# Converting weight panels up to one panel behind what the step has opened, instead of what the next step will have opened

## The chip, the cores and the metric

The program runs on one NeuronCore of one Trainium2 chip. The metric is the time of one execution on the device in microseconds (us). The kernel before took 3412.99 us (median of three runs, 3412.64 to 3414.56).

Five engines matter. PE (TensorE) does matrix products. DVE (VectorE), ACT (ScalarE) and POOL (GpSimd) work on vectors. SP (SyncE) issues the transfers from the memory outside the core. Each engine runs its own instructions in the order in which they stand in its program, and waits on semaphores where it needs a result of another.

## The reference

Two transformer blocks stand one after the other, on one sequence of 512 tokens with 1024 channels, all in float32. Cut to its large pieces:

```python
def first_block(x, mem, positions, ...):
    x = x + 0.5 * (silu(rms(x) @ wg1) * (rms(x) @ wu1)) @ wd1          # FFN, 1024 -> 2816 -> 1024
    h = rms(x)
    rq, rk, rv, rg, dq, dk, dv, mq, gates = split(h @ w_in)
    ret_out  = (rms(retention(rot(rq), rot(rk), rv)) * silu(rg)) @ ret_w_o          # 4 heads
    p        = softmax(masked scores of rms + rope of dq, dk)          # 8 heads, two maps each
    diff_out = rms((p[0] - lam * p[1]) @ dv) @ diff_w_o
    mem_out  = softmax_attention(rms(mq), keys and values of mem) @ mem_w_o
    g = sigmoid(gates + b_gate)
    x = x + (g[0] * ret_out + g[1] * diff_out + g[2] * mem_out) @ w_out
    x = x + 0.5 * (silu(rms(x) @ wg2) * (rms(x) @ wu2)) @ wd2          # FFN again
    return rms(x)

def second_block(x, p, ...):
    for layer in range(2):
        # layer 0: gated delta rule and mLSTM, 4 heads each; layer 1: sliding-window attention
        x = x + rms(mixer(rms(x)))
        x = x + rms(square(relu(rms(x) @ w_up)) @ w_down)              # 1024 -> 4096 -> 1024
        x = x + sigmoid(x @ w_ple_gate) * (p[layer] @ w_ple)
    return x
```

## The kernel before

**Layout.** Activations stay on the chip, turned: channels lie on the 128 partitions, the 512 tokens along the free axis. `HH`/`HL` hold the normed input of a product as a high and a low part, `AH`/`AL` the same of an intermediate (the FFN's hidden rows, an attention's output). A product by weights is made of three passes for each 128x128 block of weights (`mm3`, recorded as L480): high activation by high weight, low activation by high weight, high activation by low weight. So a block costs three matmuls of 128x512.

**Panels.** The weights come as 1002 panels of four blocks each (128x512, 256 KB). A panel passes through four hands. SP issues its transfer into `RAW`, a ring of 4 (`RR`), which may be refilled when the low part of the panel four before has been made. ACT copies it to `WH`, rounded. POOL computes `WL` = `RAW` - `WH`. PE uses both. `WH` and `WL` are rings of 6 (`RS`). ACT may overwrite an entry of the ring when PE has used the panel six before; the program learns this from a signal `panel_used` on the first matmul of the panel after it (L485). PE waits for `panel_hi` ahead of a panel's first matmul and for `panel_lo` ahead of its third.

**Steps.** `PLAN` is a list of 1332 steps, such as one column group of an FFN or one head's scores. Each engine walks through the whole list and does its own part of every step. While PE's program is written, `started` collects how many panels have been opened at each step's start; `started[s]` is that number ahead of step s, `started[s + 1]` the number behind it. Ahead of its own part of step s, ACT (L1825 to L1831) and POOL (L2207 to L2212) convert panels as far as `starts(s)` says (L1786 to L1792). SP issues transfers as far as a like limit (L2331), and after it the few other loads of the step (positions, the constants of the decay, the memory, `p`).

**Steps that the text speaks of.** `f_up` (first block's two FFNs) computes one row group of the gate and of the up product, 16 blocks, so 4 panels; its tail is a chain of short operations: DVE scales the up product (`TMP<-PS,RBT`) and multiplies it by the gate (`TMP<-TMP`), ACT makes the high part (`AH<-TMP`) and POOL the low part (`AL<-TMP,AH`). Of the 44 `f_up` steps 38 open 4 panels, two open 2 and four (at the start, where blocks were opened by `f_open`) none. `u` (54 steps, 2 panels) is the second block's FFN up. In the differential attention `d_q`, `d_v` and `g` open 2 panels each and `r_out` one; in `d_v` POOL also raises the heads' variances to the power -1/2 (`SM<-SM,VC` 128x16), in `r_out` it adds a gated product to `ACC`, and in `d_rope` it multiplies by the rope table (`TMP<-AR,TAB`). `c` and `f` are the projections and the norms of the delta rule; `mq` and `nqm` those of the memory attention; `e` the last product of each layer of the second block.

ACT's operations other than panels are recorded at L1805, those of POOL at L2189 and DVE's at L1082, L1085 and L1088, as helpers issue them; the names of the tiles tell them apart.

Of the kernel before, what the change touches and what calls it, by code (L numbers as in the profile page):

```python
# [19 lines left out]
RS = 6  # L20
# [113 lines left out]
class Marks:  # L134
# [20 lines left out]
    def at(self, name, *i):  # L155
        if not self.known:
            return self.sem("any"), 1
        part, count = self.known[name, *i]
        return self.sem(part), count
# [202 lines left out]
def program(nc, x_in, mem_in, p_in, pos1, pos2, lam_in, vec_in, cst_in, dm_in, wst, out, total, dry=False):  # L362
    blocks = []
    with ExitStack() as ctx:
# [83 lines left out]
        started = []  # L448
# [1336 lines left out]

        def starts(s):  # L1786


            n = -(-len(blocks) // PT)
            if PLAN[s][:2] == ("f_open", 0):  # L1790
                return min(PLAN[s][2] + 3, RS)
            return min(n, started[s + 1] - 1 + RS)  # L1792


        def scalar(e):
# [23 lines left out]
            for s, (kind, *i) in enumerate(PLAN):  # L1819
# [5 lines left out]
                while panels < starts(s):  # L1825
                    p = panels
                    e.wait_ge(*at(f"raw{p % RR}", p))
                    if p >= RS:
                        e.wait_ge(*at("panel_used", p - RS))
                    act(WH[:, p % RS, :], RAW[:, p % RR, :], ACT.Copy).then_inc(*up("panel_hi", p))  # L1830
                    panels += 1  # L1831
# [352 lines left out]
        def gpsimd(e):  # L2184
# [21 lines left out]
            for s, (kind, *i) in enumerate(PLAN):  # L2206
                while panels < starts(s):  # L2207
                    p = panels
                    h = WH[:, p % RS, :]
                    e.wait_ge(*at("panel_hi", p))  # L2210
                    tt(WL[:, p % RS, :], RAW[:, p % RR, :], f32(h), SUB).then_inc(*up("panel_lo", p))
                    panels += 1  # L2212
# [96 lines left out]
        def sync(e):  # L2309
            def land(name, *i):  # L2310
                return marks.up("dma", name, *i, by=16)

            xv = x_in.rearrange("(k p) t -> p k t", p=128)
            ov = out.rearrange("(k p) t -> p k t", p=128)
            n = -(-len(blocks) // PT)
            panels = 0

            def panel(p):
                if p >= RR:
                    e.wait_ge(*at("panel_lo", p - RR))  # L2320
                e.dma_start(RAW[:, p % RR, :], wst[p]).then_inc(*land(f"raw{p % RR}", p))

            e.dma_start(VC[:, :], vec_in).then_inc(*land("vec"))
            for k in range(8):
                e.dma_start(x(k), xv[:, k, :]).then_inc(*land(f"x{k}"))
                if k < 4:
                    panel(k)
                    panels += 1
            e.dma_start(CST[:, :], cst_in).then_inc(*land("cst"))
            for s, (kind, *i) in enumerate(PLAN):  # L2330
                while panels < min(n, started[s + 1] + RS + 2):  # L2331
                    panel(panels)
                    panels += 1
                if kind == "f_up" and i[3] == 2:
                    f = i[0]
                    if f:
                        e.wait_ge(*at("mm", "ms", 3, 3))
                    e.dma_start(ar(0).bitcast(I32), (pos1, pos2)[f]).then_inc(*land("pos", f))
                    if f == 0:
                        e.dma_start(ar(4)[:, 0:256], lam_in).then_inc(*land("lamq"))  # L2340
                        e.dma_start(DM, dm_in).then_inc(*land("dm"))
                elif kind == "mload":
                    e.wait_ge(*at("mm", "d_turn", 7, 3))
                    e.dma_start(memv, mem_in.rearrange("(k p) t -> p k t", p=128)).then_inc(*land("memx"))
                elif kind == "ple":
                    l, t = i
                    pv = p_in[l].rearrange("(k p) t -> p k t", p=128)
                    if t == 0:
                        e.wait_ge(*(at("mm", "fac", ("nqk", 3)) if l == 0 else at("s_roped", 7)))
                    else:  # L2350
                        e.wait_ge(*at("u_lo", l, 31))
                    for k in range(2):
                        e.dma_start(tmp(2 + k), pv[:, k, :]).then_inc(*land(f"p{k}", l, t))
                elif kind == "e" and i[0] == 1:
                    m = i[1]
                    e.wait_ge(*at("x_ple", 1, m))
                    e.dma_start(ov[:, m, :], x(m)).then_inc(*land("out", m))
            e.wait_ge(*at("out", 7))
# [4 lines left out]
        block.scalar(scalar)  # L2363
        block.gpsimd(gpsimd)
        block.sync(sync)
        assert dry or marks.value == KNOWN
        if dry:
# [62 lines left out]
```

## Time and profile before

| | |
|---|---|
| median of three runs | 3412.99 us |
| the profiled execution | 3414.56 us, of which its span 3412.8 us |
| mean granted clock of PE | 0.971 |
| PE busy | 3244.6 us (95% of the span) |
| POOL busy | 1742.6 us, of it 1304.0 us making `WL` |
| ACT busy | 1244.5 us, of it 619.3 us making `WH` |
| DVE busy | 1213.6 us |
| PE's waits for `WH` and for `WL` | 8.1 us (2 waits) and 2.8 us (6 waits) |

All rows are of the one profiled execution; 1.76 us of its time lie outside the span. A row of the timeline gives the start in us from the span's start, the time of the instruction (or, with a count, of the run of like instructions), the engine, the line, the operation, what it writes and reads, and in brackets how long the engine had been idle ahead of it and what released it. Matmuls overlap: a matmul of 128x512 is recorded with 0.39 us, and the next one starts 0.22 to 0.23 us after it. The granted clock is the share of PE's full speed; 1.00 stands for 2.4 GHz and the lower level for 1.2 GHz.

### The profile page before, as it was taken

Reading aid. Unit: us, or ns where it says so; the run is one execution under the profiler, and the core shown is the slowest. Engines: PE = TensorE matmul, PEld = TensorE weight load, DVE = VectorE, ACT = ScalarE, POOL = GpSimd, SP = SyncE. Lnnn points to the kernel's source line nnn. Section 1 sums busy time; section 2 is a strip of 40 time slices with the busy share of each in tenths; the row PEclk is TensorE's granted clock in tenths of the full one; section 3 lists DMA queues with packets and bytes.
Section 4 is the critical chain, followed back from the end, with each engine's and each line's share of the span. In section 5 each row is a group of like instructions: output and inputs, shape, how many; then the busy total and the mean of one; then the engine's idle time right before and its main releaser. Section 6 shows DMA issues by size and latency. Waiting matters only on the chain.

```text
span 3412.8 us, 40113 instructions
## 1 busy us (share of the span) xinstructions
PE 3244.6 (95%) x15078; PEld 2639.1 (77%) x15078; DVE 1213.6 (36%) x2152; ACT 1244.5 (36%) x2229; POOL 1742.6 (51%) x1347
## 2 busy tenths in 40 slices
PE   8999999999988999999999898999999887899998
PEld 7888778887776688788888687877888665778886
DVE  4312322214544434233224755514111456241124
ACT  4333333333444435343224323334333344443333
POOL 6555655455453465455556213246555551475563
PEclk9999999999998999999999899999999998999999
DMA  4333222232221233223333102122333220223332
GB/s 158 99 96 97 87 79 78 75 88 63 62 62 50 62 99 105 87 88 101 99 98 94 50 28 59 38 68 78 98 97 96 71 73 28 62 87 96 96 105 71
DMA packets 149839, 275.58 MB, mean 81 GB/s; under 512 B 16528, under 2 KB 17808, under 8 KB 149520
## 3 DMA queue, kind: packets, MB, share of 16 engines
q1 hardware_dynamic: 149648, 273.02, 27.1%
q8 instruction: 122, 2.00, 0.2%
q14 instruction: 69, 0.57, 0.1%
HBM read 270.86 MB, written 2.10 MB: 80 GB/s over the span
## 4 chain that ended last, share of the span: by engine, by line
PE 84%; DVE 8%; POOL 3%; issue 2%; ACT 2%; DMA 0%; SPq 0%; DVEq 0%; ACTq 0%; POOLq 0%
PE PS L480 82%; PE PS L547 2%; DVE AR L1082 1%; POOL WL L2189 1%; POOL SM L2189 1%; POOL TMP L2189 1%; DVE AR L1088 1%; DVE TMP L1082 1%; DVE AL L1082 1%; DVE HL L1088 1%; DVE TMP L1088 1%; ACT AR L1805 1%; DVE ACC L1088 1%; DVE X L1082 0%; ACT WH L1805 0%
## 5 line engine op out<-in xcount | busy, mean ns | idle before, releaser
L2189 POOL TENSOR_TENSOR WL<-RAW,WH 128x512 fp32r<-128x512 f32 x1002 | 1304.0, 1313 | 1093.3 <-ACT WH L1805 1092.4
L1805 ACT ACTIVATE WH<-RAW 128x512 fp32r<-128x512 f32 x1002 | 619.3, 627 | 1058.5 <-PE PS L480 1007.6
L480 PE MATMUL PS<-HH,WH 128*128 128x512 f32 x2296 | 915.9, 399 | 11.6 <-ACT WH L1805 8.1
L480 PE MATMUL PS<-HL,WH 128*128 128x512 f32 x2296 | 904.6, 394 | 7.7 <-DVE HL L1088 6.3
L480 PE MATMUL PS<-HH,WL 128*128 128x512 f32 x2296 | 903.6, 394 | 2.2 <-POOL WL L2189 2.2
L480 PE MATMUL PS<-AH,WH 128*128 128x512 f32 (+1 forms) x1504 | 588.2, 391 | 8.2 <-ACT AH L1805 7.3
L480 PE MATMUL PS<-AL,WH 128*128 128x512 f32 (+1 forms) x1504 | 585.6, 389 | 10.2 <-DVE AL L1082 10.1
L480 PE MATMUL PS<-AH,WL 128*128 128x512 f32 (+1 forms) x1504 | 583.7, 388 | 0.6 <-POOL WL L2189 0.6
L480 PEld LDWEIGHTS PS<-HH,WH 128*128 128x128 f32 x2296 | 436.7, 190 | 108.0 <-issue 10.4
L480 PEld LDWEIGHTS PS<-HL,WH 128*128 128x128 f32 x2296 | 436.6, 190 | 104.2 <-DVE HL L1088 12.1
L480 PEld LDWEIGHTS PS<-HH,WL 128*128 128x128 f32 x2296 | 436.1, 190 | 96.6 <-POOL WL L2189 4.2
L480 PEld LDWEIGHTS PS<-AL,WH 128*128 128x128 f32 x1504 | 286.1, 190 | 72.1 <-DVE AL L1082 15.7
L480 PEld LDWEIGHTS PS<-AH,WH 128*128 128x128 f32 x1504 | 286.1, 190 | 71.9 <-ACT AH L1805 7.4
L480 PEld LDWEIGHTS PS<-AH,WL 128*128 128x128 f32 x1504 | 286.1, 190 | 58.4 <-POOL WL L2189 1.5
L2189 POOL TENSOR_TENSOR AL<-TMP,AH 128x512 fp32r<-128x512 f32 x132 | 175.9, 1339 | 221.2 <-ACT AH L1805 220.5
L1082 DVE TENSOR_TENSOR TMP<-PS,RBT 128x512 f32<-128x512 f32 x141 | 96.7, 690 | 485.6 <-PE PS L480 483.5
L480 PE MATMUL PS<-AR 128*128 128x128 f32 (+8 forms) x1304 | 254.6, 377 | 15.4 <-DVE AR L1082 8.9
L480 PEld LDWEIGHTS PS<-AR 128*128 128x128 f32 (+2 forms) x1304 | 181.0, 202 | 78.9 <-issue 49.3
L1082 DVE TENSOR_TENSOR ACC<-ACC,PS 128x512 f32<-128x512 f32 x136 | 93.5, 688 | 273.0 <-PE PS L480 273.0
L2189 POOL TENSOR_TENSOR TMP<-TMP 128x512 f32<-128x512 f32 (+1 forms) x88 | 120.3, 1367 | 92.8 <-ACT TMP L1805 91.5
L2189 POOL TENSOR_TENSOR SM<-SM,VC 128x4 f32<-128x4 f32 (+3 forms) x47 | 67.3, 1432 | 183.6 <-DVE SM L1085 183.5
L1805 ACT ACTIVATE TMP<-TMP 128x512 f32<-128x512 f32 x132 | 82.7, 627 | 179.5 <-DVE TMP L1088 134.0
(208 smaller groups left out, 2604.6 us busy)
## 6 DMA issues: line engine op xcount, KB each, us to landing
RAW<-in_wst SPq DMA_DIRECT2D x1002, 256.0 KB, 2.6
X<-in_x SPq DMA_DIRECT2D x8, 256.0 KB, 5.6
TMP<-in_p SPq DMA_DIRECT2D x8, 256.0 KB, 3.1
out<-X SPq DMA_DIRECT2D x8, 256.0 KB, 2.0
AR<-in_dm SPq DMA_DIRECT2D x1, 1024.0 KB, 6.4
AR<-in_mem SPq DMA_DIRECT2D x1, 1024.0 KB, 5.9
CST<-in_cst SPq DMA_DIRECT2D x1, 964.0 KB, 7.8
AR<-in_pos SPq DMA_DIRECT2D x2, 256.0 KB, 3.0
```

Of the source, the lines that this page charges most:

```text
L480: return e.matmul(o, l, r, start=a, stop=z, skip_group_check=True)
L547: z = e.transpose(quarter(o, t), src(t), ident)
L1082: return e.tensor_tensor(o, a, b, op)
L1088: return e.scalar_tensor_tensor(out=o, in0=a, scalar=s, in1=b, op0=op0, op1=op1)
L1805: return e.activation(o, a, f, **kw)
L2189: return e.tensor_tensor(o, a, b, op)
```

## The change

Two limits use the panels opened ahead of a step where they used those opened behind it. ACT and POOL take `starts(s)` from `started[s] - 1 + RS`, and SP its limit from `started[s] + RS + 2`. The rings keep their sizes, and nothing is computed otherwise.

```diff
@@ -1785,11 +1785,10 @@
 
         def starts(s):
 
-
             n = -(-len(blocks) // PT)
             if PLAN[s][:2] == ("f_open", 0):
                 return min(PLAN[s][2] + 3, RS)
-            return min(n, started[s + 1] - 1 + RS)
+            return min(n, started[s] - 1 + RS)
 
 
         def scalar(e):
@@ -2328,7 +2327,7 @@
                     panels += 1
             e.dma_start(CST[:, :], cst_in).then_inc(*land("cst"))
             for s, (kind, *i) in enumerate(PLAN):
-                while panels < min(n, started[s + 1] + RS + 2):
+                while panels < min(n, started[s] + RS + 2):
                     panel(panels)
                     panels += 1
                 if kind == "f_up" and i[3] == 2:
```

A step that opens n panels so has n panels fewer converted ahead of its own operations on ACT and POOL; they follow behind these, ahead of the next step's. PE's and DVE's programs are the same as before, instruction by instruction. Two places show the move.

**ACT, first FFN, its first `f_up` steps.** `TMP<-TMP` is the gate's silu and `AH<-TMP` the high part of the hidden row of one step; `WH<-RAW` is a panel, and the name of the semaphore tells which of the four `RAW` entries it is read from. Before:

```order
L1805 ACTIVATE TMP<-TMP 128x512 [waits dve_gate]
L1805 ACTIVATE AH<-TMP 128x512 [waits dve_act]
L1805 ACTIVATE WH<-RAW 128x512 [waits pe_panel,dma_raw3]
L1805 ACTIVATE WH<-RAW 128x512 [waits pe_panel,dma_raw0]
L1805 ACTIVATE TMP<-TMP 128x512 [waits dve_gate]
L1805 ACTIVATE AH<-TMP 128x512 [waits dve_act]
L1805 ACTIVATE WH<-RAW 128x512 [waits pe_panel,dma_raw1]
L1805 ACTIVATE WH<-RAW 128x512 [waits pe_panel,dma_raw2]
L1805 ACTIVATE WH<-RAW 128x512 [waits pe_panel,dma_raw3]
L1805 ACTIVATE WH<-RAW 128x512 [waits pe_panel,dma_raw0]
L1805 ACTIVATE TMP<-TMP 128x512 [waits dve_gate]
L1805 ACTIVATE AH<-TMP 128x512 [waits dve_act]
```

The same steps now (the helper's line number is one lower, as the change takes a line away):

```order
L1804 ACTIVATE TMP<-TMP 128x512 [waits dve_gate]
L1804 ACTIVATE AH<-TMP 128x512 [waits dve_act]
L1804 ACTIVATE TMP<-TMP 128x512 [waits dve_gate]
L1804 ACTIVATE AH<-TMP 128x512 [waits dve_act]
L1804 ACTIVATE WH<-RAW 128x512 [waits pe_panel,dma_raw3]
L1804 ACTIVATE WH<-RAW 128x512 [waits pe_panel,dma_raw0]
L1804 ACTIVATE TMP<-TMP 128x512 [waits dve_gate]
L1804 ACTIVATE AH<-TMP 128x512 [waits dve_act]
L1804 ACTIVATE WH<-RAW 128x512 [waits pe_panel,dma_raw1]
L1804 ACTIVATE WH<-RAW 128x512 [waits pe_panel,dma_raw2]
L1804 ACTIVATE WH<-RAW 128x512 [waits pe_panel,dma_raw3]
L1804 ACTIVATE WH<-RAW 128x512 [waits pe_panel,dma_raw0]
```

The two panels that stood ahead of the third silu now stand behind the third `AH`, and the four that stood ahead of the fourth stand behind the fourth `AH`. From there on each group of four panels comes one step later than before, so that the group behind a step's `AH` is the one that stood behind the `AH` of the step ahead of it.

**POOL, differential attention, third head.** `SM<-SM,VC 128x16` is the power in `d_v`, `ACC<-ACC,TMP` the gated addition in `r_out`, `TMP<-AR,TAB` the rope's products. Before:

```order
L2189 TENSOR_TENSOR AL<-TMP,AH 128x512 [waits act_do]
L2189 TENSOR_TENSOR WL<-RAW,WH 128x512 [waits act_panel] x2
L2189 TENSOR_TENSOR SM<-SM,VC 128x16 [waits dve_var]
L2189 TENSOR_TENSOR WL<-RAW,WH 128x512 [waits act_panel] x3
L2189 TENSOR_TENSOR ACC<-ACC,TMP 128x512 [waits dve_r,act_sigmoid]
L2189 TENSOR_TENSOR TMP<-AR,TAB 128x512 [waits pe_mm,dve_d] x2
L2189 TENSOR_TENSOR WL<-RAW,WH 128x512 [waits act_panel] x3
```

Now:

```order
L2188 TENSOR_TENSOR AL<-TMP,AH 128x512 [waits act_do]
L2188 TENSOR_TENSOR SM<-SM,VC 128x16 [waits dve_var]
L2188 TENSOR_TENSOR WL<-RAW,WH 128x512 [waits act_panel] x4
L2188 TENSOR_TENSOR ACC<-ACC,TMP 128x512 [waits dve_r,act_sigmoid]
L2188 TENSOR_TENSOR WL<-RAW,WH 128x512 [waits act_panel]
L2188 TENSOR_TENSOR TMP<-AR,TAB 128x512 [waits pe_mm,dve_d] x2
L2188 TENSOR_TENSOR WL<-RAW,WH 128x512 [waits act_panel] x2
```

The two panels of `d_v` went behind the power, `r_out`'s one behind the gated addition, and one of those behind the rope moved on to a later step.

## Rows read from the trace of the kernel before

**Rows 1.** Page, busy time (part 1) and the chain of waits by engine (part 4).

```profile
PE 3244.6 (95%) x15078; PEld 2639.1 (77%) x15078; DVE 1213.6 (36%) x2152; ACT 1244.5 (36%) x2229; POOL 1742.6 (51%) x1347
...
PE 84%; DVE 8%; POOL 3%; issue 2%; ACT 2%; DMA 0%; SPq 0%; DVEq 0%; ACTq 0%; POOLq 0%
```

**Rows 2.** Page, costliest groups (busy, mean ns, idle before and its releaser): panels, PE's waits.

```profile
L2189 POOL TENSOR_TENSOR WL<-RAW,WH 128x512 fp32r<-128x512 f32 x1002 | 1304.0, 1313 | 1093.3 <-ACT WH L1805 1092.4
L1805 ACT ACTIVATE WH<-RAW 128x512 fp32r<-128x512 f32 x1002 | 619.3, 627 | 1058.5 <-PE PS L480 1007.6
L480 PE MATMUL PS<-HH,WH 128*128 128x512 f32 x2296 | 915.9, 399 | 11.6 <-ACT WH L1805 8.1
...
L480 PE MATMUL PS<-HH,WL 128*128 128x512 f32 x2296 | 903.6, 394 | 2.2 <-POOL WL L2189 2.2
```

**Rows 3.** Timeline of PE, first three panels behind the end of an `f_up` step.

```profile
190.48 0.39 PE L480 MATMUL PS<-HH,WH 128*128 128x512 f32 x1
...
193.20 0.39 PE L480 MATMUL PS<-HH,WH 128*128 128x512 f32 x1
...
193.65 0.39 PE L480 MATMUL PS<-HH,WL 128*128 128x512 f32 x1
```

**Rows 4.** Timeline of DVE, ACT and POOL behind that end.

```profile
190.75 0.69 DVE L1082 TENSOR_TENSOR TMP<-PS,RBT 128x512 f32<-128x512 f32 x1 [4.82 <-PE PS L480]
191.54 0.69 DVE L1082 TENSOR_TENSOR TMP<-TMP 128x512 f32<-128x512 f32 x1
...
192.27 0.63 ACT L1805 ACTIVATE AH<-TMP 128x512 fp32r<-128x512 f32 x1 [2.87 <-DVE TMP L1082]
192.81 0.62 ACT L1805 ACTIVATE WH<-RAW 128x512 fp32r<-128x512 f32 x1
...
192.98 1.29 POOL L2189 TENSOR_TENSOR AL<-TMP,AH 128x512 fp32r<-128x512 f32 x1 [2.74 <-ACT AH L1805]
194.23 2.54 POOL L2189 TENSOR_TENSOR WL<-RAW,WH 128x512 fp32r<-128x512 f32 x2
```

**Rows 5.** Timeline of PE, ACT and POOL where PE waited for a panel.

```profile
27.39 0.50 PE L480 MATMUL PS<-HH,WH 128*128 128x512 f32 x1 [0.72 <-ACT WH L1805]
...
29.12 0.63 PE L480 MATMUL PS<-HH,WL 128*128 128x512 f32 x1 [1.00 <-POOL WL L2189]
...
26.73 2.17 ACT L1805 ACTIVATE WH<-RAW 128x512 fp32r<-128x512 f32 x4
...
27.80 4.97 POOL L2189 TENSOR_TENSOR WL<-RAW,WH 128x512 fp32r<-128x512 f32 x4
```

**Rows 6.** Busy by windows (PE, PEld, DVE, ACT, POOL), then clock, DMA share, GB/s.

```profile
175.00:200.00 25.00, 25.00 (x112) 20.68 (x111) 4.21 (x7) 8.30 (x15) 14.20 (x13) 1.00 0.35 108
...
2125.00:2150.00 25.00, 23.38 (x142) 19.30 (x140) 19.52 (x31) 9.15 (x15) 8.58 (x7) 1.00 0.21 64
875.00:900.00 25.00, 20.56 (x81) 15.30 (x80) 14.45 (x29) 12.94 (x23) 11.92 (x9) 0.86 0.18 55
```

**Rows 7.** Timeline: DVE's small operations with POOL idle, and beside POOL's panels; the latter.

```profile
926.20 0.18 DVE L1082 TENSOR_TENSOR SM<-SM 128x16 f32<-128x16 f32 x1 [3.01 <-POOL SM L2189]
926.41 0.38 DVE L1088 SCALAR_TENSOR_TENSOR SM<-SM 128x16 f32<-128x16 f32 x2
...
2073.91 1.21 DVE L1082 TENSOR_TENSOR SM<-SM 128x8 f32<-128x8 f32 x1 [1.75 <-POOL SM L2189]
2075.16 1.39 DVE L1088 SCALAR_TENSOR_TENSOR SM<-SM 128x8 f32<-128x8 f32 x2
...
2073.84 2.48 POOL L2189 TENSOR_TENSOR WL<-RAW,WH 128x512 fp32r<-128x512 f32 x2
```

**Rows 8.** Timeline, third head: POOL from `r_out` to the rope, and PE's wait.

```profile
939.48 1.29 POOL L2189 TENSOR_TENSOR ACC<-ACC,TMP 128x512 f32<-128x512 f32 x1
940.72 2.54 POOL L2189 TENSOR_TENSOR TMP<-AR,TAB 128x512 f32<-128x512 f32 x2
...
946.93 0.65 PE L547 MATMUL PS<-CST,AR 128*128 128x128 f32 x4 [4.44 <-DVE AR L1088]
```

## The prediction

> **What bounds the kernel now.** I read the page's busy times first, then its chain of waits: PE is busy for 95% of the span and holds 84% of the chain [rows 1]. A step that moves instructions on ACT, POOL and SP alone can therefore win only from PE's waits, and loses wherever it makes PE wait. The costliest groups come next [rows 2]. A panel costs ACT 0.627 us and POOL 1.313 us. PE's matmuls by a high weight had idled 8.1 us in all for `WH`, those by a low weight 2.2 us for `WL`: panels are hardly ever late. ACT, ahead of its panels, had idled 1007.6 us for PE, which is the ring of 6: ACT makes the next panel as soon as PE leaves an entry. So the limit in `starts` does not slow the conversions over a stretch. It decides only on which side of a step's own operations they stand.
>
> The timeline of PE in an `f_up` stretch gives the pace [rows 3]: the first matmul of one panel starts at 190.48, of the next at 193.20, so a panel takes 2.72 us, its third matmul 0.45 us behind its first (193.65). POOL needs 1.25 us of it (two panels in 2.54 us [rows 4]). There is room for every panel, if it is begun in time.
>
> **What the change moves.** A step that opens n panels converts n fewer ahead of its own ACT and POOL operations. The old limit lets ACT stand, while such a step runs on PE, five panels beyond the step's last; the new one 5 - n, until ACT and POOL are through with the step's own operations. A step's own operations wait for the step's last matmul, mostly through DVE. So when PE ends the step it finds 1 panel ready for n = 4, 3 for n = 2, 4 for n = 1, where it found five or as many as the ring gave. The cover is 2.72, 8.16 or 10.88 us.
>
> SP's limit drops by the same n and still lies three panels beyond the conversions. SP is held by the `RAW` ring of 4 in any case, so only a few other loads go out one or two panels earlier: 0 us, with 0 to 1 for the whole edit. If its cover were gone a panel would come late by one transfer; no other row prices that.
>
> **Term 1, `f_up` with four panels: 38 steps.** The step of rows 3 and 4 ends on PE at 190.48. Its tail is DVE at 190.75 and 191.54, ACT's `AH` at 192.27, POOL's `AL` at 192.98 [rows 4]. Behind them stand an ACT `WH` at 192.81 and POOL's `WL` at 194.23. Today these are panels far ahead. After the change the same two places hold the second panel that PE needs. The first (opened at 190.48) is ready. The second:
> - `WH`: 192.81 + 0.62 = 193.43, wanted at 193.20. Late by 0.23.
> - `WL`: POOL is free of `AL` at 194.23 and the panel takes 1.25 to 1.27, so 195.50, wanted at 193.65. The third matmul is late by 1.85.
>
> At the start of the kernel PE had just such waits [rows 5]. ACT began four panels at 26.73, so the first was done about 27.3, and PE's matmul came at 27.39. POOL began four at 27.80 (4.97 us, 1.24 each), the first done at 29.04, and PE's third matmul came at 29.12: 0.08 behind it. It also shows that later panels do not stall PE again, as POOL makes one in 1.25 us and PE wants one in 2.72.
>
> So one step costs 1.85 + 0.1 to restart, plus something for the two matmuls that stand behind the short wait for `WH`; the two waits overlap, as both shift the same third matmul. I take 2.0 us, and 38 x 2.0 = 76 us. Low end: if the first displaced panel got in ahead of `AL` on POOL, PE would wait only for `WH` and one POOL operation, 0.23 + 1.25 = about 1.45 a step, 55 us. High end: the restart costs as much as it does at 0.50 instead of 0.39 us matmuls [rows 5, 3] and the tail of the next step comes later by another half panel, 2.6 a step, 100 us. Neither the chain nor PE's order holds anything that could fill the gap: the queue of PE stands behind that third matmul.
>
> The next step does not inherit the delay, because everything shifts with PE; the stall comes once in each step, every 10.88 + 2.0 us. Steps with n = 2 keep 8.16 us of cover against a delay of the first displaced `WL` of 195.50 - 190.48 = 5.02 us (a tail as in rows 4). So the 54 steps `u`, which have this tail, cost 0; so do `d`, `f_down` and `r_v`, with n = 1 or without own operations. If their tail grew by 3.1 us the cover would be gone, at 54 x the excess; no row suggests it.
>
> **Term 2, short chains in the mixers.** Here PE waits already, for chains through DVE and POOL, and not for panels. The third head's wait is 4.44 us at 946.93 [rows 8]. What counts is whether a panel conversion goes into such a chain or out of it.
> - Into it. In `d_v` two panels come from ahead of POOL's power to behind it, beside DVE's small operations on `SM`. Those take 0.18 and 0.38 (two) with POOL idle, and 1.21 and 1.39 (two) beside two panels of 2.48 us on POOL [rows 7]. That is 1.03 + 1.01 = 2.04 us a head. Seven heads: 14.3 us. By row, bounds are 0 (DVE gets in first) and 2.5 (it waits for the whole pair), a head.
> - Out of it. In `r_out` the gated addition no longer stands behind that step's panel; POOL does it while it waits for the panel, so the rope's product at 940.72 [rows 8] can begin 1.25 us earlier, in three heads: -3.8 us.
> - Twelve other places, where a power, a pair sum or a sigmoid on PE's path changes sides with one or two panels: the gates of the fourth and fifth head, one in the memory attention, four norms of the delta rule, two `to` to `ple` boundaries, two ends of `d`, and the stage `e`. Each can lose up to a pair (2.5 us) or nothing. I take 1.5 each, 18 us, since in most of them both panels come between.
>
> Sum of term 2: 14.3 - 3.8 + 18 = 28.5, with ends -21 (nothing lost, and 8 heads at 1.25 + 1.4 won) and +48 (7 x 2.5 + 12 x 2.5).
>
> The rows show operations with two `SM` operands held up beside POOL. The Trainium skill, "SBUF — State Buffer", section "SBUF: two separate sides", says that a GpSimd operation and a DVE operation with two SBUF inputs take the shared port pair as an exclusive lock, whole instruction by whole instruction. By that rule each displaced pair can block DVE; without it the seven heads would cost nothing. Rows 7 agree with it: 1.21 us is one panel's 1.24.
>
> **Sum.** 76 + 28.5 = 104.5 us. On the profiled execution: its span 3412.8 and the 1.8 us around it make 3414.6, plus 104.5 is 3519.1. That execution was 1.6 us above the median of 3412.99. I give 3518 us (+3.1%).
>
> **Rivals.**
> - A, the forecast: both terms, 3518.
> - B, PE's clock falls at the new stalls as well. In 875 to 900 one wait of 4.44 us (25 - 20.56) went with a clock of 0.86; in 2125 to 2150 one wait of 1.62 us left it at 1.00 [rows 6]. A stall of 2.0 lies much nearer to the second. If it fell: 0.86 is 7 us at 1.2 GHz out of 25, less the wait itself 2.6 us of matmuls at half speed, 1.3 us lost a stall, up to 3.5 if the wait lay outside. At 1.3: 38 x 1.3 = 49, so 3567.
> - C, the `f_up` stall doesn't come, because the second panel is made before the tail: then only term 2 is left with some short waits, 3413 + 25 = 3438. Against it stands ACT's order, in which the panels come behind `AH`.
> - D, faster. A POOL or ACT operation on the path of a mixer gets ahead of panels, as in rows 8, and PE's waits there shrink: 8 x (1.25 + 1.4) = 21, so 3392, provided the `f_up` stalls are not there. It decides only if `WL` at 194.23 is not the second panel.
> - E, the change does nothing that is felt, since ACT waits for PE's ring and not for the limit (the 1007.6 us of rows 2): 3413. True between steps, but behind a tail the order alone counts.
>
> **How the numbers follow.** Chances: A 0.68, B 0.14, C 0.10, D 0.05, E 0.03. A's own range: 3413 + 55 + 0 = 3468 to 3413 + 100 + 48 = 3561. With B the range reaches to 3575; C, D and E, together 0.18, stay out. Two runs of this kernel can be told apart at about 0.2% (7 us). Faster is D, 0.05; same is E, 0.03; slower is the rest, 0.92.
>
> **What would show it.** In the changed profile PE's rows by `WL` should have idled for POOL's `WL` about 38 times, some 1.5 to 1.9 us each, 60 to 75 us in all instead of 2.8, and by `WH` about 38 short waits. In an `f_up` stretch the stall stands at the third matmul of the second panel behind a step's end, and step follows step at 12.9 instead of 10.88 us, with a granted clock still at 1.00. `u` steps keep their pace. In the heads DVE's small operations behind the power of `d_v` become 1.0 us longer each. It is wrong if there are far fewer than 38 such waits, if the clock of the `f_up` windows is under 1.00 (B), or if the waits of the mixers shrink (D).

## The result, and the profile after

The changed kernel takes 3544.03 us (median, 3539.22 to 3546.10, four runs) against 3413.31 us: the ratio is 1.0381, 95% interval 1.0363 to 1.0398, so 124 to 136 us slower. The forecast was +104.5 us. The sign and the main cause were right, and the time lies in the stated range; some 26 us are not in the sum.

The page of the changed kernel, busy times, chain and the groups that answer to [rows 1, 2]:

```profile
PE 3285.1 (93%) x15078; PEld 2645.3 (75%) x15078; DVE 1225.5 (35%) x2152; ACT 1215.2 (34%) x2229; POOL 1727.1 (49%) x1347
...
PE 78%; DVE 10%; POOL 5%; ACT 3%; issue 2%; DMA 0%; SPq 0%; DVEq 0%; ACTq 0%; POOLq 0%
...
L2188 POOL TENSOR_TENSOR WL<-RAW,WH 128x512 fp32r<-128x512 f32 x1002 | 1291.1, 1309 | 1003.6 <-ACT WH L1804 1002.6
L480 PE MATMUL PS<-HH,WL 128*128 128x512 f32 x2296 | 908.3, 396 | 39.4 <-POOL WL L2188 39.4
L480 PE MATMUL PS<-HH,WH 128*128 128x512 f32 x2296 | 921.4, 401 | 24.8 <-ACT HH L1804 12.8
```

PE's idle time rose from 168.2 (3412.8 - 3244.6) to 258.8 us (3543.9 - 3285.1), by 90.6. Its busy time rose by 40.5 although every instruction is the same: the first matmuls after a wait are recorded longer, and some ran at the lower clock. PE's matmuls `HH` by `WL` now idle 39.4 us for `WL` where it was 2.2. The engines that convert are no busier.

PE's longest waits by cause (us in total, times, longest), after:

```profile
PE PS L480 <- POOL WL L2188: 53.8, 42, 1.6
PE PS L547 <- DVE AR L1088: 35.8, 7, 9.1
PE PS L480 <- DVE AL L1082: 23.9, 18, 4.3
PE PS L547 <- DVE SM L1088: 16.0, 3, 7.0
PE PS L480 <- DVE AR L1082: 14.5, 7, 4.9
PE PS L480 <- ACT HH L1804: 12.8, 4, 5.1
PE PS L480 <- ACT WH L1804: 12.6, 15, 7.3
```

An `f_up` step's end after the change, the counterpart of [rows 3, 4]: PE, ACT, POOL.

```profile
201.23 0.50 PE L480 MATMUL PS<-HH,WH 128*128 128x512 f32 x1
201.56 0.40 PE L480 MATMUL PS<-HL,WH 128*128 128x512 f32 x1
203.29 0.50 PE L480 MATMUL PS<-HH,WL 128*128 128x512 f32 x1 [1.34 <-POOL WL L2188]
...
200.02 0.64 ACT L1804 ACTIVATE AH<-TMP 128x512 fp32r<-128x512 f32 x1 [5.67 <-DVE TMP L1082]
200.56 2.17 ACT L1804 ACTIVATE WH<-RAW 128x512 fp32r<-128x512 f32 x4
...
200.73 1.29 POOL L2188 TENSOR_TENSOR AL<-TMP,AH 128x512 fp32r<-128x512 f32 x1 [6.68 <-ACT AH L1804]
201.98 4.99 POOL L2188 TENSOR_TENSOR WL<-RAW,WH 128x512 fp32r<-128x512 f32 x4
```

All four panels of the next step now follow `AH` and `AL` in one row. The first `WL` of the four is done at about 203.23, and PE's third matmul comes at 203.29. Such third matmuls stand at 190.38, 203.29 and 216.21: 12.91 us a step instead of 10.88, so 2.03 a step. In the two FFNs together there are 38 waits of this kind, 19 in each, with 50.6 us in all, one for each `f_up` step that opens four panels.

PE executes the same 15078 matmuls in the same order before and after, so matmul number k of one profile can be set beside number k of the other. The difference of their starts, by stretches of the program (times of the kernel before), in us:

| stretch | what is in it | changed | `f_up` old | `f_up` only | one further | p early |
|---|---|---|---|---|---|---|
| 0 to 360 | first FFN | +42.9 | -1.7 | +40.7 | +1.6 | +42.6 |
| 360 to 1200 | retention, differential attention | +18.9 | +13.1 | -0.9 | +9.7 | +11.6 |
| 1200 to 1498 | memory attention, merge | +4.4 | +4.9 | 0.0 | +1.7 | +4.9 |
| 1498 to 1850 | second FFN | +39.2 | 0.0 | +39.0 | +1.5 | +40.7 |
| 1850 to 2230 | delta rule, mLSTM | +9.9 | +8.4 | -1.6 | +5.9 | +8.7 |
| 2230 to 2320 | last `to`, first loads of `p` | +6.6 | +6.7 | +0.2 | +3.9 | +4.8 |
| 2320 to 2960 | FFN, `e`, sliding window | +2.3 | +5.5 | -0.1 | -0.5 | +4.0 |
| 2960 to the end | `to`, `p`, FFN, `e` | +7.2 | +6.8 | +0.1 | +3.6 | +3.8 |
| whole profile | | +131.1 | +43.6 | +77.5 | +27.3 | +121.0 |

A difference of about 1 us in one stretch between single profiles can be no more than a place where the granted clock fell a moment earlier or later; in the attention, where it falls often, several can add up.

### The profile page after: what moved, and what is told of

The parts are those of the page before. It is cut to its first block, busy times and chain, and to the rows that moved or that the text cites. A ratio compares the mean times of both kernels' runs of the same rounds, so it can differ in the third digit from the quotient of the medians.

```text
span 3543.9 us, 40113 instructions
## 1 busy us (share of the span) xinstructions
PE 3285.1 (93%) x15078; PEld 2645.3 (75%) x15078; DVE 1225.5 (35%) x2152; ACT 1215.2 (34%) x2229; POOL 1727.1 (49%) x1347
## 4 chain that ended last, share of the span: by engine, by line
PE 78%; DVE 10%; POOL 5%; ACT 3%; issue 2%; DMA 0%; SPq 0%; DVEq 0%; ACTq 0%; POOLq 0%
PE PS L480 77%; POOL WL L2188 2%; DVE TMP L1082 2%; POOL AL L2188 1%; DVE AR L1082 1%; PE PS L547 1%; ACT AH L1804 1%; POOL SM L2188 1%; DVE AR L1088 1%; DVE TMP L1088 1%; POOL TMP L2188 1%; ACT AR L1804 1%; DVE HL L1088 1%; DVE AL L1082 1%; ACT WH L1804 1%
## 5 line engine op out<-in xcount | busy, mean ns | idle before, releaser
L2188 POOL TENSOR_TENSOR WL<-RAW,WH 128x512 fp32r<-128x512 f32 x1002 | 1291.1, 1309 | 1003.6 <-ACT WH L1804 1002.6
L480 PE MATMUL PS<-HH,WL 128*128 128x512 f32 x2296 | 908.3, 396 | 39.4 <-POOL WL L2188 39.4
L1804 ACT ACTIVATE WH<-RAW 128x512 fp32r<-128x512 f32 x1002 | 589.3, 622 | 654.3 <-PE PS L480 487.2
L480 PE MATMUL PS<-AR 128*128 128x128 f32 (+8 forms) x1304 | 261.0, 380 | 19.4 <-DVE AR L1082 11.6
L1804 ACT ACTIVATE AH<-TMP 128x512 fp32r<-128x512 f32 x132 | 83.5, 633 | 229.0 <-DVE TMP L1082 226.9
```

Of the source, the lines that this page charges most:

```text
L480: return e.matmul(o, l, r, start=a, stop=z, skip_group_check=True)
L1804: return e.activation(o, a, f, **kw)
L2188: return e.tensor_tensor(o, a, b, op)
```

## The experiments

**Only `f_up` back to the old limit.**

```diff
-            return min(n, started[s] - 1 + RS)
+            late = PLAN[s][0] == "f_up"
+            return min(n, started[s + late] - 1 + RS)
```

> The changed kernel, but in the f_up steps ACT and POOL convert by the old limit (panels opened behind the step). Theory (the f_up stall is the bulk, and it is local): 38 steps x 2.03 us come back, and 3 to 5 us of slow matmuls with them, so about 81 us under the changed kernel: 3459 to 3467 us, and PE's waits for WL fall from 53.8 us to under 8. Rival (the late conversions of other steps would stall PE just as well once f_up no longer does): over 3480.

Measured: 3458.89 us, 1.0127 (1.0112 to 1.0142) of before. PE's waits for `WL` fell to 3.2 us in 4. Against the changed kernel that is 85 us (3544.03 - 3458.89), a little over the 81 expected, and 43 us stay. The stall is local; nothing else took its place.

**Only `f_up` by the new limit**, on the kernel before.

```diff
-            return min(n, started[s + 1] - 1 + RS)
+            late = PLAN[s][0] != "f_up"
+            return min(n, started[s + late] - 1 + RS)
```

> The kernel before, but in the f_up steps alone ACT and POOL convert by the new limit. Theory: 3413 + 81 = 3490 to 3498 us, the step of an f_up stretch 12.9 instead of 10.88 us, the granted clock there 1.00 away from the starts. Rival (most of the loss is the mixers' chains, the f_up stalls only take slack that stands there anyway): under 3470.

Measured: 3493.22 us, 1.0230 (1.0215 to 1.0245), so 73 to 84 us more, where 38 x 2.03 is 77. By the ratios the two parts alone make 78.5 + 43.4 = 121.9 us of 130; the intervals leave open whether the rest is an interaction.

**One panel further.**

```diff
-            return min(n, started[s] - 1 + RS)
+            return min(n, started[s] + RS, started[s + 1] - 1 + RS)
```

> The changed kernel with a limit one panel further (started[s] + RS, never beyond the old one), so that an f_up step ends with two panels ready instead of one. Theory (the stall is a matter of cover: the first displaced WL is ready 5.02 us behind the step's end, two panels cover 5.44 + 0.45): no f_up stall at all, and the two loads of p come in time, as one more panel is converted; what is left is part of the short chains, so 3430 to 3445 us. Rival (the stall comes from the order alone, panels behind AL, whatever their number): each f_up step still costs 1 us or more, 3475 or more.

Measured: 3440.59 us, 1.0071 (1.0055 to 1.0088), inside what was expected, though PE still waits 1.59 and 1.74 us for `HH` at the two loads of `p`. In the two FFNs all but 3 of 82 us are gone. POOL still makes the four panels behind `AL`, and PE does not stop. POOL behind a step's end, and a window on that stretch (us, PE, PEld, DVE, ACT, POOL busy, clock, DMA share, GB/s):

```profile
194.56 1.30 POOL L2188 TENSOR_TENSOR AL<-TMP,AH 128x512 fp32r<-128x512 f32 x1 [4.59 <-ACT AH L1804]
195.81 5.05 POOL L2188 TENSOR_TENSOR WL<-RAW,WH 128x512 fp32r<-128x512 f32 x4
```

```profile
175.00:200.00 25.00, 25.00 (x112) 20.68 (x112) 4.84 (x7) 7.34 (x13) 15.82 (x14) 1.00 0.35 98
```

The same order with 5.44 us of cover costs nothing, with 2.72 us it costs 2.03. So the cover (the time that PE needs for the panels that are ready) against the length of the tail (5.02 us) decides, and not the order alone.

**ACT by the old limit, POOL by the new; and the reverse.** `starts` gets a second argument, 0 or 1.

```diff
-        def starts(s):
+        def starts(s, late=0):
...
-            return min(n, started[s] - 1 + RS)
+            return min(n, started[s + late] - 1 + RS)
...
-                while panels < starts(s):
+                while panels < starts(s, 1):
```

> The changed kernel, with ACT converting by the old limit and POOL by the new. Theory (in f_up the stall is set by POOL: WL behind AL at 194.23, whatever ACT does): the f_up step stays at 12.8 to 12.9 us, but PE's waits for WH vanish there, ACT's sigmoid no longer delays panels and p's loads come in time: 3524 to 3534. Rival (ACT's late WH is what sets it): f_up falls back to 10.9 us, under 3480.

> The changed kernel, with POOL converting by the old limit and ACT by the new. Theory: in f_up POOL's panels stand ahead of AL, but wait for WH behind AH (193.43), so WL is there at 194.7 and the stall is 1.1 to 1.3 us instead of 2.03: 30 us less there; the d_v blocks of DVE go as well: 3495 to 3515. Rival (AL, now behind four panels, comes too late for f_down and costs as much again): over 3530.

Measured: with ACT by the old limit 3535.26 us (1.0359, 1.0344 to 1.0375), about 1 us above what was expected, and PE's waits for `HH` at the loads of `p`, expected to go, stay at 3.08 and 3.43 us; with POOL by the old limit 3512.88 us (1.0288, 1.0271 to 1.0305), inside. An `f_up` step's third matmul and POOL in the first of the two:

```profile
220.18 0.50 PE L480 MATMUL PS<-HH,WL 128*128 128x512 f32 x1 [1.72 <-POOL WL L2188]
...
217.63 1.28 POOL L2188 TENSOR_TENSOR AL<-TMP,AH 128x512 fp32r<-128x512 f32 x1 [6.70 <-ACT AH L1804]
218.87 3.75 POOL L2188 TENSOR_TENSOR WL<-RAW,WH 128x512 fp32r<-128x512 f32 x3
```

and in the second:

```profile
207.72 0.50 PE L480 MATMUL PS<-HH,WL 128*128 128x512 f32 x1 [0.63 <-POOL WL L2188]
...
206.38 5.02 POOL L2188 TENSOR_TENSOR WL<-RAW,WH 128x512 fp32r<-128x512 f32 x4 [5.94 <-ACT WH L1804]
211.36 1.29 POOL L2188 TENSOR_TENSOR AL<-TMP,AH 128x512 fp32r<-128x512 f32 x1
```

With `WH` made early PE waits 1.72 us in one piece, where it had 1.34 and short waits for `WH` ahead; the step is just as long (12.94 us). So POOL's place in the row sets the stall. With POOL's panels ahead of `AL` the first `WL` comes 1.25 us behind `WH`, the step takes 12.20 us, and the stall is 1.32: the 1.45 that the prediction gave as the low end of a step. That `AL` comes 5 us later costs nothing there.

**Only `d_v` by the new limit**, on the kernel before.

```diff
-            return min(n, started[s + 1] - 1 + RS)
+            late = not (PLAN[s][0] == "d_v")
+            return min(n, started[s + late] - 1 + RS)
```

> The kernel before, with the new limit in the eight d_v steps alone (differential attention). Theory (POOL's power comes first, its two panels then hold DVE's two operations on SM up by 2.04 us a head, in the later seven heads): +14 us, 3427 to 3431, and in the trace 1.2 and 1.4 us instead of 0.18 and 0.38 behind each power. Rival (the delay is absorbed by PE's work before the head's wait for the rope, which other operations set): the same 1.2 and 1.4 us, but under +5 us in all.

Measured: 3433.78 us, 1.0058 (1.0043 to 1.0073), +20 us with an interval of 15 to 25, and so more than the 14 that were expected. The third head: DVE and POOL behind the power, then PE's wait.

```profile
933.64 1.25 DVE L1082 TENSOR_TENSOR SM<-SM 128x16 f32<-128x16 f32 x1 [3.01 <-POOL SM L2190]
934.92 1.42 DVE L1088 SCALAR_TENSOR_TENSOR SM<-SM 128x16 f32<-128x16 f32 x2
...
930.71 2.89 POOL L2190 TENSOR_TENSOR SM<-SM,VC 128x16 f32<-128x16 f32 x1 [4.57 <-DVE SM L1085]
933.57 2.53 POOL L2190 TENSOR_TENSOR WL<-RAW,WH 128x512 fp32r<-128x512 f32 x2
...
956.44 0.90 PE L547 MATMUL PS<-CST,AR 128*128 128x128 f32 x3 [5.93 <-DVE AR L1088]
```

DVE's operations take 1.25 and 1.42 us, against 0.18 and 0.38 [rows 7], a delay of 2.11. Of it 1.5 us arrive in PE's wait (5.93 against 4.44 [rows 8]); five heads' waits grew by 1.44 to 1.50; a sixth grew by 1.52 and the wait behind it shrank by 1.69. In two places ahead of these heads PE waits 2.0 us more, where it had waited 0.45 or not at all. Together 11.4 us.

The rest of the delay reaches PE too, without a wait in any row. Ahead of the wait PE has four matmuls by `AR`, here in the third head, before and with `d_v` alone:

```profile
930.91 1.13 PE L480 MATMUL PS<-AR 64*128 64x512 f32 x4
...
938.35 1.72 PE L480 MATMUL PS<-AR 64*128 64x512 f32 x4
```

They take 0.59 us longer in each of the six heads; in this one the granted clock is 1.00 (936 to 943 us). Before, they start in two pairs; now they start at 0, 0.54, 0.60 and 1.14 us. In the changed kernel and with `f_up` or ACT by the old limit it is the same 0.59, with POOL by the old limit 0.4, and with `g` alone it is nothing, so it goes with `d_v`; why they no longer pair was not tried. With it 2.03 to 2.09 of the 2.11 us reach PE in each of the five heads, and 11.4 + 3.5 = 14.9 us are placed. Of this profile's 20.3 us some 5 are left, mostly single steps with no new wait at them; they look like the clock's, and that was not tried by itself.

**Only `g` by the new limit**, on the kernel before.

```diff
-            return min(n, started[s + 1] - 1 + RS)
+            late = not (PLAN[s][0] == "g")
+            return min(n, started[s + late] - 1 + RS)
```

> The kernel before, with the new limit in the 24 g steps alone. Theory (in the fourth and fifth head's g step the two WH go behind the table load and the sigmoid, 2.0 us, and the rope's product stands behind their WL): PE's waits of 5.61 and 5.60 us become 7.6, and the third head's kind lose nothing: +3 to +5 us, 3417 to 3420. Rival (the rise to 9.1 us that the changed kernel shows there is this step's alone): both waits 9.1 us, +7 us or more.

Measured: 3419.05 us, 1.0014 (1.0005 to 1.0024). PE's wait in the fourth head, before and now:

```profile
1049.28 1.12 PE L547 MATMUL PS<-CST,AR 128*128 128x128 f32 x4 [5.61 <-DVE AR L1088]
...
1044.02 1.12 PE L547 MATMUL PS<-CST,AR 128*128 128x128 f32 x4 [7.62 <-DVE AR L1088]
```

5.61 has become 7.62, as the table load (1.28 us) and the sigmoid (0.72) went ahead of the two `WH`. The fifth head's wait is 7.62 too. The changed kernel has 9.13 in both; 5.61 + 2.0 from `g` + 1.5 from `d_v` is 9.1, so the rival, which put all on `g`, falls. What was not expected: in the first three heads the waits of 4.44 us fell to 2.95, 2.95 and 2.92. There the pair of `WL` leaves the place beside DVE's two operations on `AR`, which drop from 1.16 and 1.56 us to 0.48 and 0.75. The third head, before and now:

```profile
944.05 1.16 DVE L1085 TENSOR_SCALAR AR<-AR,SM 128x512 f32<-128x512 f32 x1
945.31 1.56 DVE L1088 SCALAR_TENSOR_TENSOR AR<-AR,SM 128x512 f32<-128x512 f32 x1
...
940.14 0.48 DVE L1085 TENSOR_SCALAR AR<-AR,SM 128x512 f32<-128x512 f32 x1
940.72 0.75 DVE L1088 SCALAR_TENSOR_TENSOR AR<-AR,SM 128x512 f32<-128x512 f32 x1
```

A wait in the last head grew by 1.46 (3.92 to 5.39). These six waits together make +1.0, so the agreement of the 5 us measured with the 3 to 5 expected is in part luck: the three gains were not in it, and most of what makes up for them is not placed.

**`p` loaded earlier**, on the changed kernel.

```diff
-                elif kind == "ple":
-                    l, t = i
+                elif kind == "to" and i[1] == 4 or kind == "ple" and i[1] == 1:
+                    l, t = (int(i[0] == "nco"), 0) if kind == "to" else i
```

> The changed kernel, with the two transfers of p issued by SP five steps earlier, in the step to(n,4), ahead of that step's tail of panels. Theory (the +5.0 and +4.7 us at the two boundaries from to to ple come from SP: p's transfers stand behind a panel's, which waits for the WL that is now made behind the step's own operations): both PE waits of 4.9 and 5.1 us fall to 0 to 0.5, 3534 us, 9 to 10 under the changed kernel. Rival (ACT and POOL are busy with the displaced pair, and HH and HL stand behind it): the waits stay at 3 us or more, 3540 or more.

Measured: 3532.58 us, 1.0346 (1.0329 to 1.0362), 11 us under the changed kernel. The place in the changed kernel: PE, ACT, SP's queue, POOL.

```profile
2425.36 0.76 PE L480 MATMUL PS<-HH,WH 128*128 128x512 f32 x1 [4.92 <-ACT HH L1804]
...
2424.59 0.63 ACT L1804 ACTIVATE HH<-TMP 128x512 fp32r<-128x512 f32 x1 [4.22 <-DMA TMP<-in_p]
...
2421.60 0.91 SPq L2352 DMA_DIRECT2D TMP<-in_p  x2
...
2419.93 2.48 POOL L2188 TENSOR_TENSOR WL<-RAW,WH 128x512 fp32r<-128x512 f32 x2 [2.17 <-ACT WH L1804]
```

SP issues `p` only after a panel whose place in `RAW` is free when the first of the two `WL` at 2419.93 is made; these now stand behind the last `to`'s own operations. Before, the same issue came at 2299.16, 0.96 us ahead of the first of PE's products by `VC` that end this `to` (2300.12); here it comes 3.72 us behind it (2417.88), so 4.7 us later. The place before:

```profile
2299.16 0.91 SPq L2353 DMA_DIRECT2D TMP<-in_p  x2
...
2303.04 0.77 PE L480 MATMUL PS<-HH,WH 128*128 128x512 f32 x1 [0.35 <-ACT HH L1805]
```

With `p` earlier, PE at that place:

```profile
2414.45 0.47 PE L480 MATMUL PS<-HH,WH 128*128 128x512 f32 x1 [0.60 <-ACT HH L1804]
2417.10 0.79 PE L480 MATMUL PS<-HL,WH 128*128 128x512 f32 x1 [2.18 <-POOL HL L2188]
```

The wait for `HH` has all but gone, but POOL's `HL` stands behind the displaced pair of `WL` and takes 2.18 us of it. Theory and rival both had part of it: the loads 5 us in the two stretches with the boundaries together (13.8 to 8.6 us), the pair what is left at the two boundaries themselves (waits for `HL` of 2.18 and 2.19 us, where there had been 0.49 and 0.79). The rest of the 8.6 is not at the boundaries: a wait of 1.44 us at 2256 became 3.52, and three at 2989 to 3002 grew by 2.2 together. Some 7 us of the gain stand in the attention stretch (+18.9 to +11.6), which this edit does not touch. PE's waits there are the same in both kernels within 0.6 us in all; the rest is taken for scatter of the clock between runs, and so about 5 of the 11 us are the edit's own.

**SP's limit alone**, on the kernel before.

```diff
-                while panels < min(n, started[s + 1] + RS + 2):
+                while panels < min(n, started[s] + RS + 2):
```

> The kernel before, with SP's limit alone changed. Theory (SP is held by POOL's WL of the panel four before, so its limit does not bind; only other loads move by one or two panels): no change, 3411 to 3415 us. Rival (SP falls behind at the steps of four panels): slower by 5 us or more, with PE or ACT waiting for RAW.

Measured: 3413.96 us, 1.0000 (0.9991 to 1.0009). By itself it does nothing that can be measured.

**Gains collected**, on the kernel before: the new limit only where it took a wait away, and `p` earlier. The edit of all three (with that of `p` as above); the first branch's `g` alone has no `r_out` in it:

```diff
-            return min(n, started[s + 1] - 1 + RS)
+            late = not (PLAN[s][:2] == ("g", 0) or PLAN[s][0] == "r_out")
+            return min(n, started[s + late] - 1 + RS)
```

> The kernel before, with the new limit in the eight g steps of the first branch alone (the gates that stand in the first heads of the differential attention; the fourth and fifth head's g steps keep the old limit). Theory (the pair of WL leaves the two DVE operations on AR ahead of PE's wait): PE's three waits of 4.44 us become 2.95, and with the clock that this spares 5 to 8 us less, 3405 to 3409 us. Rival (the gain is scatter of that one profile): 3411 to 3415.

> The kernel before, with the first two transfers of p of each layer issued earlier, in the step to(n,4). Theory (ACT waited 0.68 and 0.59 us for them): 1 to 3 us less, 3411 to 3413. Rival (PE's waits there go over to ACT's copy): no change.

> The kernel before, with the new limit in the eight g steps of the first branch and in the r_out steps, and p's transfers earlier. Theory (independent gains: 1.5 us a head by g, 1.25 by r_out where the gated addition leaves its place behind the panel, 1 to 3 by p): 3400 to 3406 us, and the three waits in the heads at 1.7 us. Rival (r_out's step gives nothing, since DVE or ACT is late next): as g0_new and p_only together, 3404 to 3410.

Measured: the first branch's `g` alone 3407.86 us, 0.9983 (0.9974 to 0.9991); `p` alone 3406.71, 0.9980 (0.9971 to 0.9989); all three 3396.47, 0.9947 (0.9934 to 0.9961). The last is 17 us faster than the kernel before, the fastest of all, and 3.5 us under the range that was expected. PE's wait in the third head by `g` alone, then, with all three, the same wait and POOL ahead of it:

```profile
944.20 0.66 PE L547 MATMUL PS<-CST,AR 128*128 128x128 f32 x4 [2.95 <-DVE AR L1088]
```

```profile
942.08 0.66 PE L547 MATMUL PS<-CST,AR 128*128 128x128 f32 x4 [1.71 <-DVE AR L1088]
...
934.57 1.29 POOL L2190 TENSOR_TENSOR ACC<-ACC,TMP 128x512 f32<-128x512 f32 x1 [0.43 <-DVE ACC L1082]
936.11 1.28 POOL L2190 TENSOR_TENSOR WL<-RAW,WH 128x512 fp32r<-128x512 f32 x1 [0.24 <-ACT WH L1806]
937.35 2.55 POOL L2190 TENSOR_TENSOR TMP<-AR,TAB 128x512 f32<-128x512 f32 x2
```

4.44 to 2.95 by `g`, to 1.71 by `r_out` as well: 1.49 and 1.24 us a head. POOL does the gated addition at 934.57 while `WH` of the panel is not there yet. What a head gains by `r_out` in the end is 1.5 to 1.7 us. Behind the wait of 2.95 the granted clock is 0.61 (944 to 948), behind that of 1.71 it is 1.00 (942 to 946); against that stands a new wait of 0.96 us for ACT's `AR` a little later in each of the three heads. `p` alone gave more than was expected (6.5 instead of 1 to 3 us). At its own two places the profile shows 1.85 and 0.63 us; the rest stands in the last layer, where the granted clock of the window 3335 to 3370 is 1.00 where it was 0.90, and why it falls there in one and not in the other is open.

## Why the prediction came out as it did

**What bounds the kernel.** Right: PE, with panels made at any pace that is wanted, and a change that decides only order. The conversions got no slower (1309 ns a `WL`), and all of the loss is PE's waiting and what follows it.

**Term 1, `f_up`: 76 us.** Right in mechanism and place, and in the cost of a step. It named the third matmul of the second panel, 2.0 us a step; 2.03 was measured, 77 us alone. The 38 waits came. But the profile shows them with 1.34 us for `WL` and not 1.5 to 1.9, 50.6 us in all and not 60 to 75, and only some 13 of the 38 short waits for `WH`, as the rest of the 2.03 stands in longer records (0.50 us) and wider pitches: for such a stall the distance between steps is the measure, not the wait's row. The two FFN stretches together show 82: most of the 5 above 77 are matmuls at the lower clock in two places of the first FFN, 75 to 100 and 335 to 360 us, where the clock of the changed kernel is 0.93. A window without and one with such a place:

```profile
200.00:225.00 25.00, 22.09 (x94) 17.01 (x94) 3.45 (x5) 6.70 (x12) 12.48 (x10) 1.00 0.29 85
...
335.00:360.00 25.00, 21.75 (x85) 16.95 (x86) 2.77 (x4) 5.95 (x11) 12.42 (x10) 0.93 0.30 85
```

**Steps with two panels at no cost.** Right for `u`: from 2320 to 2710 us, where all the first layer's `u` and `d` steps lie, the changed kernel loses nothing (-0.7).

**Rival B, the clock at the stalls.** It came in two places only, with 38 stalls; the kernel with `f_up` alone has both, the one with `f_up` by the old limit neither. All else in the FFNs behind the start stays at 1.00, with one or two stalls in a window. The rows of a wait of 1.62 with a clock of 1.00 and of 4.44 with 0.86 [rows 6] pointed the right way.

**Term 2, the short chains: 28.5 us.** This is the step that failed, in size: 43 us with `f_up` taken out (38 to 49), of 28.5 forecast, inside its own ends of -21 to +48.
- `d_v`, 14.3 forecast: DVE's delay is 2.11 where 2.04 was worked out, and 2.03 to 2.09 of it reached PE in five heads, 1.5 as a wait and 0.59 as four slower matmuls. The kernel with this alone lost 20 (15 to 25), of which 14.9 are placed at waits and these matmuls: the term had the right size, and what the sum lacked is the 5 us without a wait. The Trainium skill, "SBUF — State Buffer", section "SBUF: two separate sides", has a GpSimd operation and a DVE operation that runs in a 2-port mode or has two SBUF inputs exclude each other for whole instructions. The rows of two inputs agree with it: 1.25 and 1.42 us here, and 1.56 that fell to 0.75 when POOL's pair left. The 1.16 that fell to 0.48 is a `TENSOR_SCALAR`, whose mode no row shows.
- `r_out`, -3.8 forecast for three heads: 1.24 a head, right. Not forecast in the text's sum, though its rival D held 1.4 for it: `g` takes another 1.5 a head away in the same three. So in the changed kernel these heads' waits shrank from 4.44 to between 3.15 and 3.21 us, and each head is 0.6 us faster than before, where the sum had it 0.8 slower (2.04 - 1.25).
- The twelve other places at 1.5 each, 18 forecast. Two of them cost far more: the boundaries from `to` to `ple`, 4.6 and 4.8 us longer waits of PE instead of 1.5; the two stretches of the table that hold them lose 13.8 us. The prediction priced them as an operation beside a pair of panels, and said of SP that other loads "go out one or two panels earlier: 0 us". That was the wrong question. SP's limit indeed costs nothing (3413.96 us). But a later `WL` frees its `RAW` entry later, and in SP's row `p`'s loads stand behind the panel that waits for it. The fourth and fifth head's `g` cost 2.0 each, where 1.5 was allowed. The eight others, with the clock about them, make 16.6 us by the table (4.4 + 9.9 + 2.3) where 12 were allowed.

**The sum.** 104.5 against 130.7. By the table, of the some 26 missing 6 are in the FFNs (82 for 76), 10.8 in the two stretches with the boundaries (13.8 for 3), 5.4 in the attention (18.9 for 14.3 - 3.8 + 3) and 4.6 in the eight other places. The sum had no term for the clock: it treated B as a rival for `f_up` alone, while in the mixers a wait of 4.44 already went with a clock of 0.86 [rows 6], and a longer wait may add to it. How much of the 10 us in the attention and the eight places it makes was not measured by itself.

## What to carry to other kernels

When converted operands are produced ahead by engines that also do a step's own work, what matters is how much is ready when that work begins: compare the cover left (panels ready x time of one) with the length of the step's tail, and add one item where the tail is longer. Follow the delay through every queue that a produced item frees, the DMA queue too: what stands behind it there comes late with it. And ask of each step by itself; here one rule for all lost 131 us, while the same rule in 40 of 1332 steps, with a load moved ahead, won 17.

## What the runs showed of the hardware that was not expected

A wait recorded with 1.34 us cost PE 2.03 us. From the panel's first matmul to its third it is 2.06 us (201.23 to 203.29) where it was 0.45, so 1.61 of it lie there. Another 0.28 lies ahead of the first, which came 0.51 instead of 0.23 us behind the matmul ahead of it, without a wait in its row, and 0.14 behind the third. A matmul behind such a wait is recorded with 0.50 instead of 0.39 us, and the next starts 0.33 or 0.34 instead of 0.23 us behind it.

Stalls of 2 us that come every 12.9 us leave the granted clock at 1.00 through nearly all of the two FFNs (two windows of 25 us show 0.93), and yet the mean clock over the kernel fell from 0.971 to 0.964, most of it in stretches where PE already waited. Two kernels whose PE programs are the same differ in such stretches by single jumps of about 1 us that no wait explains; one profile of each does not settle a difference of a few us there. But a difference without a wait is not always the clock's: the four matmuls by `AR` take 1.65 instead of 1.06 us to the next instruction in six heads, at a clock of 1.00 in the one shown.
